# A normalised projection: the token factor moved from the activations to the evacuation, activations stored by thirds, the first two blocks computed together

### What is the reference?

```python
def rmsnorm(x, w):
    y = xf * lax.rsqrt(jnp.mean(xf * xf, axis=-1, keepdims=True) + RMS_EPS)
    return y * w

def mixer_inputs(x, ln1, w_in, ...):          # x: 1024 prompt tokens and the sample's own
    h = rmsnorm(x, ln1)
    qa, ka, va, fa, qkv_b, z, bb, aa = split_cols(h @ w_in)   # f32
    ...
# qkv_b goes through a short convolution, SiLU and a gated delta rule (chunks);
# qa, ka, va through attention with forget gates (fa); then w_o and a squared-ReLU MLP
```

### What was edited?

The split activations are now x times `ln1`, without the token factor, and are stored as three thirds, each contiguous (also in DRAM). ScalarE makes the high part tile by tile with `ln1` as its scale, VectorE the low part. The squares and their sum come after that; their reduction runs behind the first two blocks, and the factors `rsb` are ready later. Blocks 0 and 1 are computed together, third by third, as the thirds arrive; block 0's weight is loaded ahead of x. VectorE multiplies by the factors as it evacuates each block, in its own order, ahead of the convolution of that block; ScalarE evacuates the gates alone. The SiLU of z is one instruction at block 21.

```diff
-            sp.dma_start(prm[:, :], prm_d).then_inc(prm_in, 16)
-            for g in range(3):
-                sp.dma_start(x_all[:, :, g * G3:(g + 1) * G3], xT[:, :, g * G3:(g + 1) * G3]).then_inc(x_in[g], 16)
-            for n in range(3):
-                load_weight(n, win[n])
+            load_weight(0, win[0])
+            for g in range(3):
+                sp.dma_start(x_all[:, g], xT[g]).then_inc(x_in[g], 16)
+                if g < 2:
+                    load_weight(g + 1, win[g + 1])
...
+            def x_high(g):
+                act.wait_ge(x_in[g], 16)
+                for k in range(KT):
+                    ins = act.activation(act_hi[:, g, k], x_all[:, g, k], ACT.Copy, scale=prm[:, PR_LN1 + k:PR_LN1 + k + 1])
...
+            x_high(0)
+            high_part(1)
+            x_high(1)
+            x_high(2)
             squares(0)
             squares(1)
+            copy_gates(0)
             squares(2)
+            copy_gates(1)
+            high_part(2)
+            copy_gates(2)
+            for g in range(3):
+                log_mean(g)
+            act.wait_ge(ss_read, 3)
+            act.activation(rsb[:, :], rsb[:, :], ACT.Exp, scale=-0.5).then_inc(rs_ready, 1)
...
+            def evacuate(n):
+

+                for g, (a, w) in enumerate(groups(n)):
+                    dve.wait_ge(group_done, through(n - 1) - 3 + g + 1)
+                    src, f = PS[:, bank(n, g), 0:w], rs[:, a:a + w]
+                    if m is not None:
+                        ins = dve.tensor_tensor(cb[:, m % 2, 3 + a:3 + a + w], src, f, ALU.mult)
...
             def gates_in():
-                dve.wait_ge(evacuated, 3)
+                dve.wait_ge(gate_copied, 3)
+                dve.wait_ge(rs_ready, 1)
+                link(dve.tensor_tensor(T1[0:96, :], T1[0:96, :], rsb[0:96, :], ALU.mult))
...
                 if n == 1:
                     gates_in()
+                if n >= 2:
+                    evacuate(n - 1)
                 if n == 2:
                     gates_out()
                 if m is not None:
                     convolve(m)
...
+            pe.wait_ge(first_split, 2)
             for g in range(3):
-                sums_x(g)
-            for n in range(NBLK):
+                first_high(0, g)
+                if g < 2:
+                    first_high(1, g)
+                    first_low(0, g)
+                else:
+                    first_low(0, g)
+                    first_high(1, g)
+                first_low(1, g)
+            for n in range(2, NBLK):
+                if n == 2:
+                    sums_x(0)
+                    sums_x(1)
...
+                    if (n, g) == (2, 0):
+                        sums_x(2)
...
                 if name == "qk":
-                    pe.wait_ge(evacuated, through(KV0 + 2 * i))
+                    blocks_freed(pe, KV0 + 2 * i)
```

More of the change, by code:

```diff
@@ L200, in hymba_share @@
         at = 7168
-        act_hi = place("act_hi", [P, KT, TOK], at, F32R)
-        act_lo = place("act_lo", [P, KT, TOK], at + 32832, F32R)
-        x_all = place("x_all", [P, KT, TOK], at + 32832)
+        act_hi = place("act_hi", [P, 3, KT, G3], at, F32R)
+        act_lo = place("act_lo", [P, 3, KT, G3], at + 32832, F32R)
         ACT_AT = at
@@ L217, in hymba_share @@
         X4 = place("X4", [P, NT * H, P], at)
-        sq_x = place("sq_x", [P, 2, KT, G3], at)
+        sq_x = place("sq_x", [P, 3, KT, G3], at - 16416)
         at += 16480
@@ L223, in hymba_share @@
         lt_t = place("lt_t", [P, 2, H, P], at + 8224)
-        sqq = place("sqq", [P, H * NO + 8], at + 12320)
-        at += 16384
+        rsb = place("rsb", [P, TOK], at + 12320)
+        at += 16448
         Z_AT = at
@@ L240, in hymba_share @@
         nat = place("nat", [P, 2, NT, P], at)
-        rs_x = place("rs_x", [P, 2, G3], at)
+        rs_late = place("rs_late", [P, TOK], at + 4096)
         qb = place("qb", [P, MIX], at)
-        at += 8192
+        at += 8224
         RING_B = at
+        x_all = place("x_all", [P, 3, KT, G3], at)
+        sqq = place("sqq", [P, H * NO + 8], at + 16448)
         kTh = place("kTh", [P, 2, TOK], at)
@@ L297, in hymba_share @@
         x_in = [sem(f"x_in{g}") for g in range(3)]
-        consts, padded, t1_zero = sem("consts"), sem("padded"), sem("t1_zero")
-        sq_ready, sq_added, ss_made, std_ready, xn_ready, hi_ready, lo_ready, lo_dve = (sem(s) for s in (
-            "sq_ready", "sq_added", "ss_made", "std_ready", "xn_ready", "hi_ready", "lo_ready", "lo_dve"))
+        consts, zeroed = sem("consts"), sem("zeroed")
+        sq_ready, sq_added, ss_made, ss_read, rs_ready, hi_ready, lo_ready = (sem(s) for s in (
+            "sq_ready", "sq_added", "ss_made", "ss_read", "rs_ready", "hi_ready", "lo_ready"))
+        gate_made, gate_copied = sem("gate_made"), sem("gate_copied")
         raw_in, spare_in = [sem(f"raw_in{i}") for i in range(3)], [sem(f"spare_in{i}") for i in range(4)]
-        first_hi, w_hi_done, w_lo_done, xo_ready = sem("first_hi"), sem("w_hi_done"), sem("w_lo_done"), sem("xo_ready")
+        first_split, w_hi_done, w_lo_done, pool_copied = sem("first_split"), sem("w_hi_done"), sem("w_lo_done"), sem("pool_copied")
         group_done, evacuated = sem("group_done"), sem("evacuated")
@@ L337, in hymba_share, with blocks_made, blocks_freed, nat_slot @@
         yl_ready, y_ready, y_out = sem("yl_ready"), sem("y_ready"), sem("y_out")
+        def blocks_made(eng, n):
+            if n == GATE:
+                eng.wait_ge(gate_made, 3)
+            else:
+                eng.wait_ge(group_done, through(n) - 3)
+        def blocks_freed(eng, n):
+            if n == GATE:
+                eng.wait_ge(gate_copied, 3)
+            else:
+                eng.wait_ge(evacuated, through(n) - 3)
+        def nat_slot(name, i):
+            return 0 if name == "av" else NAT_AT[name, i] % 2
+        def own_cols(width):
+            return slice(G3 - width, G3)
         def taken(task):
@@ L390, in wait_used @@
                 before = max(m for m in (n - 2, *SPARE) if m < n and (SPARE[m] % 2 == n % 2 if m in SPARE else not own(m)))
-                eng.wait_ge(group_done, through(before))
+                blocks_made(eng, before)
         def low_part(eng, n):
@@ L426, in load_weight @@
                 m = slot_before(n)
-                if n in SPARE or own(m):
-                    sp.wait_ge(group_done, through(m))
+                if n in SPARE or own(m) or 0 <= m < 2:
+                    blocks_made(sp, m)
                 elif m >= 0:
-                    sp.wait_ge(w_lo_done, splits(m))
+                    sp.wait_ge(w_lo_done, splits(m) - 1)
                 sp.dma_start(raw, src).then_inc(s, 16)
             sp.dma_start(prm[:, :], prm_d).then_inc(prm_in, 16)
+            load_weight(0, win[0])
             for g in range(3):
-                sp.dma_start(x_all[:, :, g * G3:(g + 1) * G3], xT[:, :, g * G3:(g + 1) * G3]).then_inc(x_in[g], 16)
-            for n in range(3):
-                load_weight(n, win[n])
+                sp.dma_start(x_all[:, g], xT[g]).then_inc(x_in[g], 16)
+                if g < 2:
+                    load_weight(g + 1, win[g + 1])
             sp.dma_start(cm[0:H, :], real[0]).then_inc(rows_in, 16)
@@ L481, in _ @@
             sp.dma_start(tail_o, tail[:, :, :]).then_inc(out_done, 16)
-            sp.wait_ge(group_done, through(NBLK - 1))
+            blocks_made(sp, NBLK - 1)
             for i in range(2):
@@ L533, in _ @@
             sp.wait_ge(qg_ready, 1)
-            sp.dma_start(xo_t[:, :, :], xT[:, :, OWN0:TOK]).then_inc(xo_in, 16)
+            sp.dma_start(xo_t[:, :, :], xT[2][:, :, own_cols(NO)]).then_inc(xo_in, 16)
             for j in range(3, 7):
@@ L584, in _ @@
             pool.wait_ge(consts, 5)
[L585 to L591, removed]
+            pool.memset(T1[96:128, :], 0.0).then_inc(zeroed, 1)
+            pool.wait_ge(zeroed, 1)
+            pool.memset(cm[64:64 + H, :], 1.0).then_inc(zeroed, 1)
+            pool.wait_ge(zeroed, 2)
+            pool.memset(cm[64:64 + H, :].rearrange("h (c i) -> h c i", i=P)[:, :, 0:1], 0.0).then_inc(zeroed, 1)
+            pool.wait_ge(zeroed, 3)
             pool.iota(iota[:, :], [[0, NPG]], base=0, channel_multiplier=1).then_inc(consts, 1)
@@ L596, in _ @@
             pool.wait_ge(in0, loaded0)
[L597 to L601, removed]
+            pool.tensor_copy(hi0, raw0).then_inc(first_split, 1)
+            pool.wait_ge(first_split, 1)
+            pool.tensor_tensor(lo0, raw0, hi0.bitcast(F32), ALU.subtract).then_inc(first_split, 1)
             def gather(dst, src, s):
@@ L612, in _ @@
                     gather(clf, cache_lf, clf_in)
-                if n == 1:
-                    pool.wait_ge(ss_made, 3)
[L616 to L623, removed]
+                if n == 2:
+                    pool.wait_ge(lo_ready, 6)
+                    pool.wait_ge(sq_ready, 3)
+                    cs = own_cols(NO + 4)
```

(192 more changed lines are left out.)

3 lines of the change are left out of this document (removed).

### What did one profiled run look like?

The page is one execution under the profiler, slowest core; times in us unless marked ns, Lnnn a source line. Parts: engine busy times, 40 slices in busy tenths (PEclk is TensorE's granted clock), DMA queues, the critical chain, the costliest instruction groups (busy, mean ns, idle before and its releaser), DMA issues.

```text
span 584.9 us, 8688 instructions; the slowest of 8 cores (571.9 to 584.9 us)
## 1 busy us (share of the span) xinstructions
PE 507.4 (87%) x3674; PEld 481.9 (82%) x3674; DVE 223.0 (38%) x432; ACT 189.0 (32%) x276; POOL 133.4 (23%) x104
## 2 busy tenths in 40 slices
PE   0135989798989999999999996998889999999995
PEld 0025988688888989797979886997889999999995
DVE  0499298544546952426541020244333200000002
ACT  2464423677624357431313022211132210000003
POOL 3052421111150003611111036725590000000000
PEclk9996999899999999999999997779799999999998
DMA  5710211021232984411007029425499999997000
GB/s 162 238 39 0 73 37 36 2 71 47 71 102 66 313 249 111 127 37 37 2 3 177 2 67 297 161 70 174 150 266 314 310 340 330 319 343 268 2 1 36
DMA packets 59758, 79.67 MB, mean 136 GB/s; under 512 B 15788, under 2 KB 44608, under 8 KB 59720
## 3 DMA queue, kind: packets, MB, share of 16 engines
q1 hardware_dynamic: 51368, 71.50, 40.0%
q0 software_dynamic: 1536, 4.21, 2.2%
q10 hardware_dynamic: 6816, 3.41, 2.0%
HBM read 70.15 MB, written 8.97 MB: 135 GB/s over the span
## 4 chain that ended last, share of the span: by engine, by line
PE 62%; DVE 16%; ACT 7%; DMA 6%; issue 4%; another core or an unknown queue 3%; SPq 0%; DVEq 0%; ACTq 0%
PE PS L1630 10%; PE PS L1635 10%; PE PS L1469 6%; PE PS L1474 6%; PE PS L1470 6%; DVE acc L1033 4%; DMA x_all<-xT 4%; DVE x_all L967 3%; DMA bv_d<-nat 2%; PE PS L1567 2%; PE PS L1552 2%; PE PS L1528 2%; PE PS L1368 1%; DVE acc L1034 1%
## 5 line engine op out<-in xcount | busy, mean ns | idle before, releaser
L1469 PE MATMUL PS<-act_hi,hi_a 128*128 128x342 f32 x384 | 126.6, 334 | 0.5 <-ACT hi_a L708 0.5
L1470 PE MATMUL PS<-act_lo,hi_a 128*128 128x342 f32 x384 | 122.6, 323 | 0.0
L396 POOL TENSOR_TENSOR lo_a<-raw_a,hi_a 128x1024 fp32r<-128x1024 f32 x16 | 42.4, 2652 | 211.3 <-ACT hi_a L708 211.3
L1469 PEld LDWEIGHTS PS<-act_hi,hi_a 128*128 128x128 f32 x384 | 74.0, 193 | 1.7 <-issue 1.6
L1470 PEld LDWEIGHTS PS<-act_lo,hi_a 128*128 128x128 f32 x384 | 74.0, 193 | 1.0 <-issue 1.0
L1474 PE MATMUL PS<-act_hi,lo_a 128*128 128x342 f32 x384 | 68.1, 319 | 0.0
L1474 PEld LDWEIGHTS PS<-act_hi,lo_a 128*128 128x128 f32 x384 | 61.7, 188 | 0.0
L1630 PE MATMUL PS<-a_t,raw_c 128*128 128x130 f32 x512 | 59.1, 275 | 0.0
L1635 PE MATMUL PS<-u_t,raw_c 128*128 128x130 f32 x512 | 58.8, 275 | 0.0
L1630 PEld LDWEIGHTS PS<-a_t,raw_c 128*128 128x128 f32 x512 | 58.2, 190 | 0.0
L1635 PEld LDWEIGHTS PS<-u_t,raw_c 128*128 128x128 f32 x512 | 58.0, 191 | 0.0
(11 more groups left out here) (291 smaller groups left out, 834.5 us busy)
## 6 DMA issues: line engine op xcount, KB each, us to landing
raw_c<-wup SPq DMA_DIRECT2D x32, 512.0 KB, 18.5
raw_c<-wdn SPq DMA_DIRECT2D x32, 512.0 KB, 18.5
raw_a<-win SPq DMA_DIRECT2D x23, 512.0 KB, 4.9
x_all<-xT SPq DMA_DIRECT2D x3, 1368.0 KB, 20.7
wo_t<-wo SPq DMA_DIRECT2D x8, 512.0 KB, 11.0
spare_a<-win SPq DMA_DIRECT2D x6, 512.0 KB, 6.3
kn_d<-nat SPq DMA_DIRECT2D x4, 512.0 KB
kn_g<-kn_d SPq DMA_DIRECT2D x8, 256.0 KB, 7.3
```

The lines of the kernel that those rows point to most:

```text
L396: eng.tensor_tensor(lo, raw, hi.bitcast(F32), ALU.subtract).then_inc(w_lo_done, 1)
L1469: pe.matmul(out, hi[:, k, 0:m], act_hi[:, k, cs], start=(k == 0), stop=False)
L1470: pe.matmul(out, hi[:, k, 0:m], act_lo[:, k, cs], start=False, stop=False)
```

### What were the times without the change?

| what | value |
|---|---|
| time, median of 3 runs | 588.39 us |
| profiled execution: its time, span of its slowest core | 586.6 us, 584.9 us |
| busy in the span: PE, DVE, ACT, POOL | 87%, 38%, 32%, 23% |
| chain that ended last: PE, DVE, ACT, DMA | 62%, 16%, 7%, 6% |
| PE busy in 0 to 40 us | 4.96 us |
| PE busy in 100 to 140 us | 32.38 us |
| PE busy in 240 to 340 us | 100.00 us |
| DVE, ACT busy in 100 to 140 us | 18.43 us, 27.64 us |

### What was expected?

Limits: serial gate work at the start, VectorE in the key blocks, TensorE in the attention blocks. Sum -16 + 5 + 3 - 2 + 13 = +3 us, no clear change: 590 us, range 574 to 601; within 2%: 0.67.

### Faster or slower?

Run time went up by 2.1%.

The changed kernel takes 599.99 us (median of 10 runs, 598.24 to 617.24) against 588.3 us for the kernel before it in the same runs: a ratio of 1.0206, 95% interval 1.0174 to 1.0238. So it is slower; whether by more or less than 2% the interval leaves open. Medians and ranges here are of all runs, while the ratios leave out those runs in which the cores of one die worked at a lower granted clock than in the others. The profiled execution took 598.83 us. The page of its slowest core, core 7, in parts: span, TensorE's busy tenths and granted clock in 40 slices, the chain that ended last, and one group of matmuls, those of the scores ("qk").

The account below looks back on a forecast made before the run.

Parts of the forecast that it names:

- TensorE starts early, but half of the gain is eaten by the gate rows: Start: blocks 0 and 1 end near 40 us instead of near 69; gate rows at about 70 instead of 86.1, 16 gained.
- 5 us lost in the key blocks, 3 in the value blocks, 2 given back: Key and value blocks: VectorE's added multiplies cost 5 and 3 us; SiLUs out of ScalarE's way return 2 us.
- The score steps wait 6.8 and 5.0 us for the evacuation, and 1 us more at the first, 13 us lost: Attention blocks: "qk" waits for VectorE's evacuation behind eight inversion steps; stalls 6.8 and 5.0 us, about 1 more, 13 lost.
- The way to slower that was named: Factors at 57 us rather than 50, attention stalls bring the clock down: 603 us; slower by over 2% given 0.10.
- The way to faster that was named: Start: x lands much earlier by thirds, giving 574 us; faster by over 2% was given 0.23.
- That nothing is made up behind was taken for granted: Behind the attention blocks: the +3 us sum has no term for time regained there.

### Why was the prediction right in its outcome, and where it missed?

The forecast was no clear change, 590 us, with a range of 574 to 601 us; the kernel took 599.99 us, 2.06% above the one before (interval 1.74% to 2.38%). That is inside the range by 1 us, and the distance from the 590 us is nearly all in one term.

The main cause of the slowdown: in the attention blocks TensorE, which had no gap there, must wait twice for VectorE to evacuate a key block, because that evacuation stands behind a stretch of triangular inversion in VectorE's order. The waits are 6.5 and 4.7 us, TensorE's granted clock falls from 1.00 to 0.50 in each, and the score products and the next projection products run at half speed. That loses 24 us, and the key and value blocks with the start of block 21 lose another 5 to 9, against 18 gained at the start. With those two evacuations put ahead of the inversion, and nothing else moved, the changed kernel took 578.93 us, 1.65% below the one before.

- **"TensorE starts early, but half of the gain is eaten by the gate rows": right, from rows that were partly misread.** Blocks 0 and 1 were expected to end near 40 us instead of 69, and ended at 40.1. The gate rows were expected at about 70 us, a gain of 16; they were ready at 68.0, a gain of 18. TensorE stood 14.9 us for them, because the token factors came only at 48.6 us and the serial gate statements behind them keep their length. But the 22.6 us that the forecast gave for the landing of the first third, and the 50.2 us for the first product, are those of the second third. On core 7 the first third landed at 13.0 us and lands at 12.0 now; the first product ran at 39.6 us and runs at 14.2.
- **"5 us lost in the key blocks, 3 in the value blocks, 2 given back": the sum was about right, the parts were not.** From the gate rows to the end of the key blocks every core took 71.3 us before and 72.7 after: 1.4 us instead of 5. From there to the last value block 2.9 to 5.6 us were lost, 3.5 on core 7. No core shows the 2 us given back. From the gate rows to the first sums of the attention blocks, six cores lost 5.1 to 6.1 us, against the 6 forecast; cores 7 and 5 lost 8.4 and 8.7: at the start of block 21 TensorE showed 2.9 us of gaps there with no wait in the profile, and ran at half clock behind them. With ScalarE evacuating blocks 2 to 8 in VectorE's place, and the token factor left out there, the key blocks took 71.3 us again and the first sums came 4 to 6 us earlier, but the time, 599.53 us, didn't change measurably.
- **"The score steps wait 6.8 and 5.0 us for the evacuation, and 1 us more at the first, 13 us lost": the waits were right (6.5 and 4.7; none at the first), the price was the step that failed.** It was put at the waits alone; two steps cost 23.8 us (the time from one head to the next was 43.6 and 41.4 us instead of 30.6). The missing half is the clock. With filler products keeping TensorE at work in the same waits the clock stayed at 1.00 and the loss in this stage was 11.7 us; the kernel took 591.41 us, about the forecast. And the kernel before, given nothing but two such waits (5.6 and 3.8 us), took 611.82 us, 4.0% more. The Trainium skill, on its page TensorE: Matmul & The Clock Gate, section "HAM oscillation — how this bites in real kernels", describes a loop in which the wait for data between bursts of matmuls makes each burst start at the lower clock again; the trace agrees, with the score products at 8.8 us instead of 4.4 and the next 16 products at 0.285 us each instead of 0.157.
- **The way to slower that was named** had both parts, late factors and a clock brought down by the waits, and 603 us. The first did not happen (factors at 48.6 us, not 57); the second did. On core 7 the start gained 2 us more than forecast and the blocks behind it lost 2 more, so the clock makes up nearly all of the difference between 590 and 600 us. It should have been in the sum: the trace of before already had the first products behind an idle stretch of 6.9 us at 0.32 us each instead of 0.157.
- **The way to faster that was named**, x landing much earlier by thirds, and 574 us, did not happen: on core 7 the first third landed 1 us earlier, and the last was there at 23.8 us instead of 28.7.
- **That nothing is made up behind was taken for granted, and held in the mean.** From the last score transposes to the end core 7 took 236.2 us before and 236.1 after. The mean of the eight cores was 234.1 and 233.2, but single cores took up to 10.6 us more or 6.1 less, which no run explains.

### What carries over to other kernels?

Before work moves to another engine, look up in that engine's own order what stands ahead of it, and what the receiver does meanwhile: here VectorE was only 40% busy, and two evacuations in the wrong place cost more than the whole gain at the start. A wait of several microseconds on a busy TensorE is priced at the wait plus the half clock behind it, here about twice the wait (23.8 us for 11.2 us of waits); to tell the two apart, fill the wait with products that nobody reads. And a faster start is worth what the next serial stage lets through: 25 us for the first product, 29 at the end of blocks 0 and 1, 18 at the gate rows.

### What did the runs show of the hardware that was not expected?

A copy of four columns on VectorE took ten times as long beside a subtraction on GpSimd. VectorE of the changed kernel, in order of time:

```profile
92.46 1.36 DVE L1011 TENSOR_TENSOR cb<-PS,rsb 128x342 f32<-128x342 f32 x3
93.85 1.84 DVE L1059 COPY tail<-cb 128x4 f32<-128x4 f32 x1
...
110.32 1.73 DVE L1059 COPY tail<-cb 128x4 f32<-128x4 f32 x1
```

And GpSimd, in order of time:

```profile
93.28 2.39 POOL L418 TENSOR_TENSOR lo_a<-raw_a,hi_a 128x1024 fp32r<-128x1024 f32 x1 [14.32 <-ACT hi_a L735]
```

The same copy took 0.17 us at 75.8 us, where GpSimd was idle; here it ended with GpSimd's instruction, at 95.7 us, while the multiplies out of PSUM, the last of which overlaps that instruction, kept their 0.45 us. The Trainium skill, on its page SBUF — State Buffer, section "Who interferes with whom", says that a copy in a two-port mode and a GpSimd instruction exclude each other for the whole instruction; both rows agree, though they do not show which mode the copy was in.

The gaps at the start of block 21 (2.9 us on core 7, with the clock at 0.83 in 210 to 220 us) appear in the changed kernel's trace on cores 5 and 7; on core 6 they are 1.5 us, on the others 0.4 us or less. What they are was not tried.
